# Preparing the first pair of each value table beside the last pairs of the up table

**Profiler page.** How to read it: one execution, slowest core, us unless ns; L and a number is a source line. 1 busy time by engine, 2 the same in 40 slices (tenths; PEclk the granted TensorE clock), 3 DMA queues, 4 the chain that set the end, 5 groups by cost and what they waited for, 6 DMA issues and landing times.

```text
span 3441.7 us, 53771 instructions
## 1 busy us (share of the span) xinstructions
PE 3273.3 (95%) x20550; PEld 2993.0 (87%) x20550; DVE 2404.9 (70%) x3955; ACT 1430.8 (42%) x1692; POOL 1078.4 (31%) x670
## 2 busy tenths in 40 slices
PE   7999889999999999899989999999998999999998
PEld 5999689756777999899989999997788999988787
DVE  6877577685763599978749989886665965016665
ACT  5434244322543333366523333333334468444443
POOL 0110000010000387767744335530002976740000
PEclk9999799989999999999999999999999999999999
DMA  8874156451012377799999999983124659768885
GB/s 315 333 291 166 49 201 249 153 180 61 1 68 92 110 270 250 248 342 392 384 351 387 384 389 410 409 314 110 37 74 148 223 196 308 257 230 287 299 289 206
DMA packets 305190, 814.27 MB, mean 237 GB/s; under 512 B 21760, under 2 KB 188928, under 8 KB 253696
## 3 DMA queue, kind: packets, MB, share of 16 engines
q1 hardware_dynamic: 241856, 583.07, 47.0%
q0 software_dynamic: 58752, 213.94, 16.5%
q10 hardware_dynamic: 4416, 15.05, 1.1%
HBM read 722.84 MB, written 89.13 MB: 236 GB/s over the span
## 4 chain that ended last, share of the span: by engine, by line
PE 65%; DVE 11%; DMA 6%; issue 3%; POOL 3%; ACT 2%; SPq 0%; DVEq 0%; POOLq 0%; ACTq 0%
PE ps L2730 16%; PE ps L3035 10%; PE ps L3043 9%; PE ps L1675 5%; DMA arena<-activations 4%; PE ps L861 3%; PE ps L2297 3%; POOL arena_split L2703 3%; PE ps L1420 2%; PE ps L2752 2%; PE ps L318 2%; PE ps L872 2%; PE ps L1403 2%; PE ps L2137 1%; DVE arena L2768 1%
## 5 line engine op out<-in xcount | busy, mean ns | idle before, releaser
L2703 POOL TENSOR_TENSOR arena_split<-ring,arena_split 128x1024 fp32r<-128x1024 f32 x256 | 644.9, 2531 | 933.4 <-ACT arena_split L2657 932.6
L2730 PE MATMUL ps<-xT_split,arena_split 128*128 128x384 f32 (+1 forms) x4096 | 917.3, 312 | 18.4 <-POOL arena_split L2703 11.1
L2730 PEld LDWEIGHTS ps<-xT_split,arena_split 128*128 128x128 f32 x4096 | 698.7, 192 | 19.8 <-issue 17.3
L2730 PE MATMUL ps<-hT_split,arena_split 128*128 128x384 f32 (+1 forms) x2048 | 635.7, 310 | 0.0
L3043 PE MATMUL ps<-arena_split 128*128 128x384 f32 x3072 | 535.9, 335 | 12.3 <-DVE arena_split L2995 12.3
L3043 PEld LDWEIGHTS ps<-arena_split 128*128 128x128 f32 x3072 | 534.7, 188 | 13.6 <-issue 12.6
L285 DVE TENSOR_TENSOR arena_split<-ring,arena_split 128x2048 fp32r<-128x2048 f32 x128 | 292.9, 2292 | 249.3 <-ACT arena_split L279 248.4
L2968 ACT ACTIVATE arena_split<-ring 128x2048 fp32r<-128x2048 f32 x128 | 245.5, 1918 | 479.5 <-PE ps L3043 284.6
L279 ACT ACTIVATE arena_split<-ring 128x2048 fp32r<-128x2048 f32 x128 | 244.4, 1915 | 381.6 <-PE ps L861 133.3
L2730 PEld LDWEIGHTS ps<-hT_split,arena_split 128*128 128x128 f32 x2048 | 392.7, 192 | 0.0
L2992 DVE TENSOR_TENSOR arena_split<-ring,arena_split 128x2048 fp32r<-128x2048 f32 x128 | 293.1, 2290 | 105.0 <-ACT arena_split L2968 104.7
(11 more groups left out here) (318 smaller groups left out, 5184.0 us busy)
## 6 DMA issues: line engine op xcount, KB each, us to landing
ring<-in_weights SPq DMA_DIRECT2D x396, 1024.0 KB, 5.1
arena<-in_side_weights POOLq DMA_DIRECT2D x152, 512.0 KB, 6.0
gates<-arena SPq DMA_DIRECT2D x48, 512.0 KB, 11.6
arena<-gates SPq DMA_DIRECT2D x32, 768.0 KB, 12.5
arena<-activations SPq DMA_DIRECT2D x64, 384.0 KB, 10.7
activations<-arena SPq DMA_DIRECT2D x128, 128.0 KB, 2.2
gates<-arena SPq DMA_DIRECT2D x16, 1024.0 KB, 7.8
arena<-gates SPq DMA_DIRECT2D x64, 256.0 KB, 5.0
```

Source lines behind the costliest of these rows:

```text
L2703: pool.tensor_tensor(low, self.raw(f)[:, j, :], high.bitcast(F32), ALU.subtract)\
L2730: mm = pe.matmul(k.ps[:, j, 0:self.T], self.u[:, 2 * (f % 2) + j, a, t * P:(t + 1) * P], self.h[b][:, t, :], start=n == 0, stop=n == 3 * D ...
```

**Timings so far.**

| what | before |
|---|---|
| median of runs | 3437.85 us |
| the profiled execution's own time | 3443.52 us |
| its span | 3441.7 us |
| TensorE matmul busy | 3273.3 us, 95% |
| VectorE, ScalarE, GpSimd busy | 70%, 42%, 31% |
| last up product to first value product, layer 0 | 1767.61 to 1779.29 |
| the same, layer 1 | 3067.11 to 3075.47 |
| value copies of ScalarE that wait for a pair's end, layer 0 | 1790.28, 1798.60, 1806.86 |
| the same, layer 1 | 3084.08, 3089.53, 3094.92 |
| weighted copy and its low part, layer 1 | 0.63 and 0.69 us |
| all idle time of TensorE before value products (layer 0, layer 1) | 12.3 and 10.8 us |

**Task.**

```python
def peer(h, w_q, sub_keys, u_tab, v_tab):
...
    def block(args):
        tb, eb, gb = args
        act = jax.nn.gelu(jnp.einsum('td,thkd->thk', tb, jnp.take(u_tab, eb, axis=0)), approximate=False)
        return jnp.einsum('thk,thkd->td', gb * act, jnp.take(v_tab, eb, axis=0))
```

**Modification.** The activations and gates of pairs 0 and 1 are loaded from pair 60 of the up table on, as soon as all gates are stored. ScalarE makes the high part of the first value pair within pair 62, VectorE its gate product and low parts before it closes the stage, and ScalarE the high part of the weighted rows after the last gelu. TensorE no longer waits for the stage to be closed, but for the last gelu, the gates' copies and the gathered dot products, and for the first pair's low parts. ScalarE doesn't wait for it either. The two turning buffers of `PeerHidden`'s activations move out of the arena, where the weighted rows are now written early: to the columns of `hT` and `xT` that the up products don't read.

```diff
 class PeerHidden(PeerTable):
...
-        self.act = [k.room(8192, 2, 3, P), k.xT[:, 0:6, 0:P].rearrange("p (j x) t -> p j x t", j=2)] if l == 0 else\
-            [k.room(8192 + b * 2 * T, 2, 1, T) for b in range(2)]
+        self.act = [x[:, 0:6, 0:P].rearrange("p (j x) t -> p j x t", j=2) for x in (k.hT, k.xT)] if l == 0 else\
+            [k.hT[:, 2 * b:2 * b + 2, SEQ:BOTH].unsqueeze(2) for b in range(2)]
...
     def sync(self, sp, load):
...
+            if isinstance(c, int) and c == self.pairs - 4:
+                self.values.first_loads(sp)
...
     def scalar(self, act):
...
+            if isinstance(c, int) and c == self.pairs - 2:
+                self.values.high(act, 0, 0, 0, 4)
...
         self.walk(act, body, lots=lots)
         if self.gather:
             self.gather.scalar(act)
+        self.values.weighted_high(act, 0, 0)
...
     def vector(self, dve):
...
         self.walk(dve, None, lots=lots)
         if gather:
+            gather.last_dots(dve)
+        dve.wait_ge(k.chunk_products, self.g + self.pairs)
+        self.values.weigh(dve, 0, 0, 0, 4)
+        if gather:
             gather.weigh(dve)
         self.finish(dve, (self.gelus, 2 * self.pairs),
...
 class PeerValues(PeerTable):
...
+    def first_loads(self, sp):
 
         for stored in self.hidden.stored:
             sp.wait_ge(stored.sem, stored.at(8 * PIECES * self.T // self.tokens))
         for stored in self.hidden.acts_stored:
+            sp.wait_ge(stored.sem, stored.at(16))
+        for c in range(2):
+            self.gate_load(sp, c, c)
+            self.pair_loads(sp, c, c)
+
+    def high(self, act, c, f, i, step):
+        k = self.k
+        self.wait_loaded(act, f, i, step)
+        if not first(c, 2):
+            act.wait_ge(self.products.sem, c + self.products.at(-1))
+        act.activation(self.v[:, f % 2, 0, :], k.ring[:, (self.g + f) % RING, :], ACT.Copy).then_inc(self.v_high.sem, 1)
+
+    def weighted_high(self, act, c, f):
+        act.wait_ge(self.weighed.sem, c + self.weighed.at(1))
+        act.activation(self.weighted[:, f % 2, 0, :, :], self.act[:, f % 2, :, :], ACT.Copy).then_inc(self.w_high.sem, 1)
...
     def scalar(self, act):
         k = self.k
-        k.enter(act, self.s)
 
         def body(c, f, i, step):
...
+            if not first(c, 1):
+                self.high(act, c, f, i, step)
+                self.weighted_high(act, c, f)
...
     def vector(self, dve):
...
         def body(c, f, i, step):
...
+            if not first(c, 1):
+                self.weigh(dve, c, f, i, step)
...
     def tensor(self, pe):
-        k = self.k
-        k.enter(pe, self.s)
+        k, hidden = self.k, self.hidden
+        pe.wait_ge(hidden.gelus.sem, hidden.gelus.at(2 * self.pairs))
+        pe.wait_ge(hidden.copied.sem, hidden.copied.at(hidden.T // LOT))
+        if self.gather:
+            pe.wait_ge(hidden.gather.dotted.sem, hidden.gather.dotted.at(PAIRS))
```

More of the change, by code:

```diff
@@ L2518, in dot, with last_dots, weigh @@
            .then_inc(self.dotted.sem, 1)
-    def weigh(self, dve):
+    def last_dots(self, dve):
         while self.taken < PAIRS:
             self.dot(dve)
+    def weigh(self, dve):
         dve.wait_ge(self.gelu.sem, self.gelu.at(1))
@@ L2928, in __init__, with gate_load, pair_loads @@
         self.products = k.count_of("peer_v_products", n)
-    def sync(self, sp, load):
+        hidden.values = self
+    def gate_load(self, sp, c, f):
+        sp.dma_start(self.gate[:, f % 2, :], self.gates[:, one(c)].rearrange("p group n t -> p (group n t)"))\
+          .then_inc(self.gate_loaded[f % 2].sem, 16)
+    def pair_loads(self, sp, c, f):
+        sp.dma_start(self.act[:, f % 2, :, :], self.acts[bass.ds(c * 2, 2)].rearrange("two p t -> p two t"))\
+          .then_inc(self.act_loaded[f % 2].sem, 16)
+    def first_loads(self, sp):
         for stored in self.hidden.stored:
@@ L2934, in sync @@
         for stored in self.hidden.acts_stored:
+            sp.wait_ge(stored.sem, stored.at(16))
[11 more added lines that the diff above has]
+        act.activation(self.weighted[:, f % 2, 0, :, :], self.act[:, f % 2, :, :], ACT.Copy).then_inc(self.w_high.sem, 1)
+    def sync(self, sp, load):
+        for stored in self.hidden.acts_stored:
             sp.wait_ge(stored.sem, stored.at(16 * (self.pairs // self.hidden.bufs - 2)))
         pairs_of = self.rows // 2
[L2939 to L2945, removed]
         def body(c, f, i, step):
@@ L2950, in body @@
                 sp.wait_ge(self.w_low.sem, c + self.w_low.at(1))
-                pair_loads(c + 2, f)
+                self.pair_loads(sp, c + 2, f)
             if f % pairs_of == pairs_of - 1 and (not isinstance(c, int) or c + 2 * pairs_of < self.pairs):
[L2953 to L2957, removed]
+                self.gate_load(sp, i * (step // pairs_of) + (f // pairs_of + 2), f // pairs_of)
         walk(sp, 0, self.pairs, 4, body)
@@ L3008, in vector, with weigh @@
         self.finish(dve, (self.back, 16), (self.products, self.pairs))
+    def weigh(self, dve, c, f, i, step):
+        k, par = self.k, f % 2
+        nth = i * (step // 2 * 16) + (f // 2 + 1) * 16
+        group = f * 2 // self.rows
+        gate_loaded = self.gate_loaded[group % 2]
+        dve.wait_ge(gate_loaded.sem, i * (step // self.rows * 16) + gate_loaded.at((group // 2 + 1) * 16))
+        dve.wait_ge(self.act_loaded[par].sem, nth + self.act_loaded[par].at(0))
+        act = self.act[:, par, :, :].rearrange("p two (n t) -> p two n t", t=self.tokens)
+        of = f * 2 % self.rows
+        gate = self.gate[:, group % 2, :].rearrange("p (n row t) -> p row n t", row=self.rows, t=self.tokens)[:, of:of + 2]
+        dve.tensor_tensor(act, act, gate, ALU.mult).then_inc(self.weighed.sem, 1)
+        dve.wait_ge(self.v_high.sem, c + self.v_high.at(1))
+        dve.tensor_tensor(self.v[:, par, 1, :], k.ring[:, (self.g + f) % RING, :],
+                          self.v[:, par, 0, :].bitcast(F32), ALU.subtract).then_inc(k.chunk_products, 1)
+        dve.wait_ge(self.w_high.sem, c + self.w_high.at(1))
+        dve.tensor_tensor(self.weighted[:, par, 1, :, :], self.act[:, par, :, :], self.weighted[:, par, 0, :, :].bitcast(F32),
+                          ALU.subtract).then_inc(self.w_low.sem, 1)
     def gpsimd(self, pool):
```

**Predicted.** Both seams between up and value tables were taken as bounded by a chain, not throughput. Gross gain 9.0 + 2.7 in layer 0 and 6.6 + 3.1 in layer 1, 21.4 us, less 4, gave 17 us: 3421 us, range 3415 to 3429.

**Outcome.** The kernel needs nearly the same time, 0.27% less.

Timed against the kernel before in the same rounds, the changed kernel took 0.9973 of its time, with a 95% interval of 0.9961 to 0.9984: 3433.3 us median against 3443.73, 20 runs each. Times of one and the same kernel spread by 20 to 30 us (3421.66 to 3451.71 for the changed one), and the longer series put the time before 6 us over the first three runs. By that ratio the gain is about 9.3 us, with 5.5 to 13.4 in the interval (the two medians alone lie 10.4 us apart). The profiled execution has a span of 3431.0 us (before: 3441.7).

What follows compares the result with a forecast made beforehand.

Steps and rivals of the forecast that it cites:

- the term for what comes back in layer 0: Layer 0's second and third value pairs: waits for side load and gathered rows give back 4 us of the gain.
- The forecast of 6.6 us for the wait and 3.1 for the clock: Layer 1's seam: gross gain of 6.6 us less TensorE wait plus 3.1 us from the first pair's clock.
- The forecast that nothing comes back in layer 1: Layer 1's value stage: with no side work there, none of its gain is given back.
- TensorE was to wait 2.7 us: Layer 0's seam: TensorE still waits about 2.7 us, where it idled 11.67 us before.
- so short a pause keeps the clock: Both seams: remaining pauses of about 2.7 us (layer 0) and 1.8 us (layer 1) were expected to keep TensorE's clock.
- forecast 11.7: Layer 0's first value pair: gross gain of 9.0 us in the wait plus 2.7 us in the clock.
- moving 2.4 MB of loads ahead: Layer 0's seam: loading this earlier brings side load and gathered rows forward by some microseconds, not all 11.
- strongest rival: Layer 0 keeps nearly nothing, pauses drop the clock; only layer 1's 6.6 us stay, about 3433 us; within 0.2%, chance 0.06.

Runs made afterwards that it cites:

- the second series: The unaltered full change timed again, on another chip, against the kernel before: 0.9974 (0.9963 to 0.9985), 8.9 us.

**Why the prediction missed.**

The forecast was 3421 us, 17 us under the kernel before; measured was a ratio of 0.9973, about 9 us, at 3433.3 us. The direction was right and the size was not. About 8 us of gain are missing; the term for what comes back in layer 0 accounts for some 2 to 4 of them, and in the profiles some 4 to 6 went in a stage for which the forecast had no term, the up stage of layer 0. About 6 us of the distance in absolute time is no fault of the mechanism: the median before was 3437.85 us in three runs and 3443.73 us in twenty.

**Main cause of the measured gain: the seam of layer 1.** The first value pair is prepared under the last up products, TensorE waits 1.81 us in place of 8.38, and it keeps its full clock, so that the first pair takes 5.8 us in place of 8.6. From last gelu to last value copy the layer went from 353.2 to 343.7 us. With the change in layer 1 alone the kernel took 0.9973 of the time before (0.9955 to 0.9991, a gain of 3.1 to 15.5 us), the same ratio as with the whole change, in another series. The intervals are too wide to show what layer 0 adds in the times. The forecast of 6.6 us for the wait and 3.1 for the clock, 9.7 together, stands against 9.5 in the first profile. The forecast that nothing comes back in layer 1 held only there. In the five other profiles with this part of the change the last store before the stage is closed landed later, and 0.3 to 1.7 us came back at the second pair; over all six, 6.5 to 10.1 us were left at the end of the stage.

**Right in the wait, less sure in the clock: the start of layer 0.** TensorE was to wait 2.7 us and waited 2.59 us. The forecast held that so short a pause keeps the clock. In the first profile it did: the first pair took 8.59 us and ended 11.5 us earlier than before, forecast 11.7. In a second profile of the same kernel the same pause was followed by a first pair of 10.14 us, and 9.9 us were left of the gain.

**The step that failed: "I put 4 us there", the term for what comes back in layer 0.** The forecast kept 7.7 of 11.7 us in this layer; 4.1 and 5.5 us (two profiles) were left at the stage's end. In the first profile 7.6 us came back: of the 11.5 us gained at the end of the first pair, 3.9 were left at the end of the second. The term was 4 us, and it was mis-sized in two ways. First, moving 2.4 MB of loads ahead was to bring the first side load forward too. VectorE took it 11.0 us after the last gelu, against 11.4 before; it could not land earlier, since GpSimd still issued it 3.6 us after the last gelu, once the stage was closed, and it needed 7.4 us at a DMA share around 1.0. TensorE, however, was done with its first pair 11.5 us earlier, so it met VectorE's stand of 7.7 us as a pause of 4.7. The gathered rows did come forward, from 22.1 to 17.3 us, and held nobody. Second, the pause was counted as a pause alone. It also lowered the granted clock (0.58 and 0.83 in the windows that follow), and the second pair took 11.3 us in place of 8.3. So 4.7 + 3.0 = 7.7 us came back where 4 were set. In the second profile it was 2.8 us of pause and about 1.9 of clock, with about 1.6 of clock lost already in the first pair: about 6.2 in all.

The forecast had named this itself as its strongest rival: side load and gathered rows that land no earlier, and short pauses that drop the clock all the same, so that layer 0 keeps nearly nothing and the time is about 3433 us, within 0.2% of before (chance 0.06). The side load did land no earlier, the rows did. The clock fell in some profiles after the pause of 2.59 us, never after that of 1.81. That the median is 3433.3 us is coincidence: layer 0 kept 4 to 5 us in its value stage, the gain was 0.27%, and the longer series put the time before 6 us higher.

**What holds the second pair.** With VectorE's first side step put behind the preparation of the second pair, that pair ran without a pause; so it was VectorE's stand before the side load that held it. TensorE then waited 7.0 us before the third pair, for gathered rows. With the rows put behind the third pair's preparation too, it waited 6.0 us before the fourth. In both pauses the DMA share was about 1.0. With the loads issued 12.8 us before the last gelu, VectorE had them at hand, but the last stores landed in 11.9 us in place of 2.6 and closed the stage so late that TensorE waited 3.2 us before the second pair, which ended at 26.1 us after the last gelu (27.1 and 25.7 in two profiles of the change). Over the stretch to the last value copy these kernels took 532.7, 528.6 and 527.8 us, the change 527.6 and 526.2, and three kernels with layer 0's seam as before 531.7, 530.8 and 532.2. So three other orders moved the pause and didn't remove it.

That the bytes of this stretch must cost TensorE these microseconds, whatever the order, is argued and not shown. For it speaks that the DMA engines are full behind the seam. From 1778 us on, the windows of the first profile show 404 to 418 GB/s. The Trainium skill, page "Perfetto Trace Analysis", section "Roofline", puts what a single core's 16 DMA engines can move at about 435 GB/s; the trace agrees, with 417 GB/s at a DMA share of 1.04. Against it speaks that they stand nearly idle twice: in the changed kernel for 4 us around the last gelu (share 0.14, 41 GB/s), and in the kernel with early loads just while TensorE waits for the second pair (0.14, 37 GB/s). There VectorE had that pair's data and stood for the last stores, because it closes the stage first. A kernel with early loads that prepares the second pair before it closes the stage was not run, nor one with the side loads issued right behind the last gelu, so an order without the pause may exist.

**What stays open.** The two value stages of the first profile add up to 4.1 + 9.5 = 13.6 us, the times say 9.3 (5.5 to 13.4) and, in the second series, 8.9. In the profiles the difference lies in the up stage of layer 0: from first to last gelu it took 602.8 us before and 607.1 and 608.6 us in two profiles of the change, 4.3 and 5.8 us more. Whether the change makes it longer stays open. In eight profiles it took 601.8 to 616.8 us, among them 602.8 and 610.5 us for the same code of layer 0 and the same buffers, and the 601.8 belong to a kernel with the whole change and early loads. ScalarE waits there for stores of gates and activations (TensorE lost 1.1 us to it in one of the two and 5.8 in the other). The moved buffers could add to it, since the stores from the moved one of layer 0 land in 5.3 us in place of 4.6 in the first profile, but in 4.7 in the second, and in the first those from the buffer that stayed went from 4.8 to 5.2 as well. With the moved buffers alone the kernel took 0.9993 (0.9977 to 1.001). That neither shows nor excludes a cost of a few microseconds.

**What to carry to other kernels.**

When a wait in front of a stage is taken away, ask what stands behind the same stage boundary on the other engines: here GpSimd's first loads were still sent only after the boundary, and VectorE's fixed order put such a load between two pairs. Reordering the consumers, or sending the loads earlier, here only picked who waits. Before the DMA engines are blamed for that, look at their share within the pause itself: it was about 1.0 in two of these kernels and 0.14 in a third, where VectorE had stood for a late store before it turned to data that was there. A new pause is to be priced with the clock that it may cost, up to 3 us here, not with its length alone.

**What the hardware showed.**

What a short pause of TensorE costs in clock isn't the same from run to run. Five profiles have the same pause of 2.59 us before layer 0's first value pair, behind a busy stretch at 1.00. In two of them the products that follow run at full pace (8.59 us for one pair, 25.23 for three), in three about 1.6 us are lost (10.14 and 10.15 us for one pair, 18.50 for two). A pause of 1.81 us before layer 1's first pair cost no clock in any of six profiles. After the pause of 4.69 us 3.0 us were lost, and after those of 11.7 us (layer 0) and 8.4 us (layer 1) in the kernel before 2.7 and 3.1: among these three the loss doesn't grow with the pause. The Trainium skill, page "TensorE: Matmul & The Clock Gate", section "What's actually happening", gives 1.2 and 2.4 GHz as the two levels; the trace agrees, with 0.50 and 1.00 of full speed in the windows.

A store of 192 KB that landed in 2.6 us with few loads around took 11.9 us when 4 side loads of 512 KB and 5 gathered rows' loads had been issued up to 13 us ahead of the last gelu, although these went through another queue. The weight load of 1 MB ahead of it in its own queue was the same in both kernels. That the stores waited because both queues share the 16 DMA engines is the likely reading; which part of the 9 us they waited behind that weight load isn't resolved.
